# Expert weights of a routed FFN loaded in order of use, then as 4 MB doubles with 32 KB runs

## The edit

The two odd uses of slots go. The first 40 chunks are loaded one by one and in order of use through nine slots (`LINE`). After them the slots are four adjacent pairs (`DOUBLES`); the ninth, in `gates`, is no longer used. Two gate/up chunks become one load of 4 MB, in which each partition reads 32 KB in one run from HBM where it read 16 KB; the two down chunks of an expert stay two loads of 2 MB with a semaphore each, issued together. A double is issued when PE has read both chunks that were in it. The last expert goes one chunk at a time again, its last ones in halves. To make adjacent pairs, the six ring slots become one tensor, as do `reg_a` and `reg_b`, with the gathered tokens `xT` moved to the front. The first two chunks are issued as soon as the attention outputs are transposed, ahead of the wait for the last projection chunk.

```diff
 RING = 6
-LEAD = 20
 EXTRA = 3
+LINE = (7, 6, 4, 5, 0, 1, 8, 2, 3)
+SINGLES = 40
+DOUBLES = ((0, 1), (2, 3), (6, 7), (4, 5))
+PER = 6
...
-        slots = [r[:, :] for r in ring]
-        slots += [reg_b[:, 0:SLOT], gates[:, :, :].rearrange("p j s -> p (j s)"), reg_a[:, 0:SLOT]]
+        wide = [ring_all[:, i * SLOT:(i + 2) * SLOT] for i in range(0, RING, 2)]
+        wide.append(reg_ab[:, 2048:2048 + 2 * SLOT])
+        slots = [x[:, i * SLOT:(i + 1) * SLOT] for x in wide for i in range(2)]
+        slots.append(gates[:, :, :].rearrange("p j s -> p (j s)"))
...
+        def load_wide(eng, e, n):
+
+            m, w = n % 3, n % 4
+            if m < 2:
+                dst = wide[DOUBLES[w][0] // 2].rearrange("p (k c) -> p k c", k=4)
+                eng.dma_start(dst, gate_up_rows(e, 4 * m, 4)).then_inc(landed_wide[w], 16)
+            else:
+                for j, done in enumerate((landed_wide[w], landed_down[w])):
+                    eng.dma_start(slots[DOUBLES[w][j]].rearrange("p (b c) -> p b c", b=4), down_rows(e, j)).then_inc(done, 16)
+
+        def chunk_read(eng, t, c):
+
+            if c < 5:
+                eng.wait_ge((used, gu_ps, used, gu_ps, used)[c], t * (3, 2, 3, 2, 3)[c] + (1, 1, 2, 2, 3)[c])
+            else:
+                eng.wait_ge(dn_ps, t + 1)
+
+        def wide_read(eng, r, per, base, n):
+
+            chunk_read(eng, r * per + (base + n // 3), 2 * (n % 3) + 1)
...
+            sp.wait_ge(oT_ps, 2)
+            single(0)
+            single(1)
             in_chunk_read(sp, NIN - 1)
-            for c in range(2):
-                expert_load(sp, 0, c, False)
-            sp.wait_ge(oT_ps, 2)
-            expert_load(sp, 1, 0, True)
-
-            sp.wait_ge(gate_ps, NGB // 2)
             for t in range(TT):
                 sp.dma_start(xres[:, t, :], a["x"][0, t * P:(t + 1) * P, :]).then_inc(x2_in, 16)
+            single(2)
+            single(3)
             sp.wait_ge(br_ps, KB)
-            expert_load(sp, 0, 2, False)
-            expert_load(sp, 0, 3, False)
+            single(4)
+            single(5)
             sp.wait_ge(mT_ok, KB)
-            expert_load(sp, 1, 1, True)
-            expert_load(sp, 1, 2, True)
+            single(6)
             sp.wait_ge(wo_ps, 2 * TT)
-            expert_load(sp, 0, 4, False)
-            expert_load(sp, 0, 5, False)
...
-            with sp.Fori(0, LEAD // 2) as i:
-                for u in range(2):
-                    load_first(i * 2 + (u + 2), i * 2 + (u + 2), u == 1)
-                    load_last(i * 2 + (u + 1), i * 2 + (u + 1))
-
-            with sp.Fori(LEAD // 2, NE // 2 - 1) as i:
-                for u in range(2):
-                    load_last(i * 2 + (u + 1), i * 2 + (u + 1))
-                    load_first(i * 2 + (u + 2), i * 2 + (u + 2), u == 1)
-            load_last(NE - 1, NE - 1, 2)
+            single(7)
+            single(8)
+
+            for i in range(len(LINE), SINGLES):
+                chunk_read(sp, (i - len(LINE)) // PER, (i - len(LINE)) % PER)
+                single(i)
+
+            for n in range(8, 12):
+                i = max(i for i in range(SINGLES - len(LINE), SINGLES) if LINE[i % len(LINE)] in DOUBLES[n % 4])
+                chunk_read(sp, i // PER, i % PER)
+                load_wide(sp, GROUP + n // 3, n)
+
+            def wide_group(r, per, base, e, count=12):
+
+                for n in range(count):
+                    wide_read(sp, r, per, base if n >= 4 else base - GROUP, n - 4 if n >= 4 else n + 8)
+                    load_wide(sp, e + n // 3, n)
+
+            with sp.Fori(2, NE // GROUP - 1) as g:
+                wide_group(g, GROUP, 0, g * GROUP)
...
+            wide_group(behind, GROUP, 2 * GROUP, NE - GROUP, 9)
+            for c in range(PER):
+                n = 9 + c // 2
+                if c % 2 == 0:
+                    wide_read(sp, behind, GROUP, 2 * GROUP, n - 4)
+                load_single(sp, NE - 1, c, DOUBLES[n % 4][c % 2], c in (3, 5))
```

More of the change, by code:

```diff
@@ L171, in sb_split @@
             return t, nc.alloc_sbuf_tensor_at(name + "_r", [P, n], F32R, offset=nc.sbuf_base - 4 * n)
-        pairs_of = [sb_split(f"ring{i}", SLOT) for i in range(RING)]
-        ring = [x[0] for x in pairs_of]
-        ring_r = [x[1] for x in pairs_of]
+        ring_all, ring_all_r = sb_split("ring", RING * SLOT)
+        ring = [ring_all[:, i * SLOT:(i + 1) * SLOT] for i in range(RING)]
+        ring_r = [ring_all_r[:, i * SLOT:(i + 1) * SLOT] for i in range(RING)]
         ps = [ctx.enter_context(nc.psum_tensor(f"ps{i}", [P, 2 * BANK], F32)) for i in range(4)]
@@ L186, in build @@
         reg_t, hT_hi_f = sb_split("reg_t", KB * SEQ)
-        reg_a = sb("reg_a", [P, TT * QKW])
-        reg_b = sb("reg_b", [P, TT * QKW])
+        reg_ab = sb("reg_ab", [P, 2 * TT * QKW])
+        reg_a, reg_b = reg_ab[:, 0:TT * QKW], reg_ab[:, TT * QKW:2 * TT * QKW]
         vflat_t, vflat_r = sb_split("vals", TT * VW)
@@ L254, in build @@
         GW = GROUP * SLOTS
-        xT = [reg[:, SLOT:SLOT + 4 * GW].rearrange("p (k s) -> p k s", k=4) for reg in (reg_a, reg_b)]
+        xT = [reg_ab[:, i * 4 * GW:(i + 1) * 4 * GW].rearrange("p (k s) -> p k s", k=4) for i in range(2)]
         glu_g, glu_s = (reg_r[:, D + i * BANK:D + (i + 1) * BANK] for i in range(2))
@@ L323, in build @@
         landed = [sem(f"landed{i}") for i in range(RING + EXTRA)]
+        landed_wide, landed_down = ([sem(f"{n}{i}") for i in range(len(DOUBLES))] for n in ("landed_wide", "landed_down"))
         landed_half, landed_row = sem("landed_half"), sem("landed_row")
@@ L396, in chunk_of @@
             return slot[:, 0:KB * w].rearrange("p (k c) -> p k c", k=KB)
-        PER = 6
-        def eslot(c, odd):
-            return RING + c if odd and c < EXTRA else (n_pre + c) % RING
         w_in = a["w_in"][0]
-        def expert_load(eng, e, c, odd, parts=1):
-            slot, done = slots[eslot(c, odd)], landed[eslot(c, odd)]
-            if c < 4:
[L410 to L416, removed]
-            else:
[L419 to L425, removed]
@@ new lines, in gate_up_rows, with down_rows, load_single @@
+        def gate_up_rows(e, k, n):
+            return a["w_gate_up"][0][bass.ds(e, 1)].rearrange("o (p k) c -> p (o k) c", k=KB)[:, k:k + n, :]
+        def down_rows(e, j):
+            return a["w_down"][0][bass.ds(e, 1)].rearrange("o (n p b) c -> p (o n) b c", p=P, n=2)[:, j, :, :]
+        def load_single(eng, e, c, s, halved=False):
+            done = landed[s]
+            if c < 4:
+                dst, src = slots[s].rearrange("p (k c) -> p k c", k=2), gate_up_rows(e, 2 * c, 2)
+                half = landed_row
+            else:
+                dst, src = slots[s].rearrange("p (b c) -> p b c", b=4), down_rows(e, c - 4)
+                half = landed_half
+            n = dst.shape[1]
+            if halved:
+                eng.dma_start(dst[:, 0:n // 2, :], src[:, 0:n // 2, :]).then_inc(half, 16)
+                eng.dma_start(dst[:, n // 2:n, :], src[:, n // 2:n, :]).then_inc(done, 16)
+            else:
+                eng.dma_start(dst, src).then_inc(done, 16)
@@ new lines, in wide_read, with is_single, slot_of, single_uses @@
+        def wide_read(eng, r, per, base, n):
+            chunk_read(eng, r * per + (base + n // 3), 2 * (n % 3) + 1)
+        def is_single(g, u, c):
+            return type(g) is int and g * GROUP * PER + u * PER + c < SINGLES
+        def slot_of(g, u, c, final):
+            if is_single(g, u, c):
+                return LINE[(g * GROUP * PER + u * PER + c) % len(LINE)]
+            return DOUBLES[(3 * u + c // 2) % 4][c % 2]
+        def single_uses(s):
+            return len([i for i in range(SINGLES) if LINE[i % len(LINE)] == s])
@@ new lines, in wait_chunk @@
+        def wait_chunk(eng, g, u, c, behind):
+            final = behind is not None and u == GROUP - 1
+            n = 3 * u + c // 2
+            s = slot_of(g, u, c, final)
+            if is_single(g, u, c):
+                eng.wait_ge(landed[s], pre_land[s] + 16 * ((g * GROUP * PER + u * PER + c) // len(LINE) + 1))
+            elif final:
+                eng.wait_ge(landed[s], pre_land[s] + 16 * (single_uses(s) + 1))
+            else:
+                r, base = (g, 0) if behind is None else (behind, 2)
+                if c == 5:
+                    eng.wait_ge(landed_down[n % 4], r * 16 + (16 * base - (16 if n % 4 in (1, 2) else 0)))
+                elif c % 2 == 0:
+                    eng.wait_ge(landed_wide[n % 4], r * 48 + (48 * base + 16 * (n // 4 - 4)))
@@ L473, in _, with single @@
                              w.rearrange("(k p) c -> p k c", p=P)[:, b0:b0 + nb, :]).then_inc(landed[home(n)[0]], 16)
-            in_chunk_read(sp, NIN - 1)
-            for c in range(2):
-                expert_load(sp, 0, c, False)
-            sp.wait_ge(oT_ps, 2)
-            expert_load(sp, 1, 0, True)
-            sp.wait_ge(gate_ps, NGB // 2)
+            def single(i, halved=False):
```

(60 more changed lines are left out.)

## The program it belongs to

```python
def routed_ffn(h, w_router, b_router, w_gate_up, b_gate_up, w_down, b_down):
    logits = (xt @ w_router + b_router).astype(jnp.float32)
    top_v, top_i = lax.top_k(logits, TOP_K)
    gate = jax.nn.softmax(top_v, axis=-1)
    ...
    def expert_block(args):
        tok, e = args
        xb = x_pad[tok]
        gu = xb @ w_gate_up[e] + b_gate_up[e]
        g, u = gu[:, :D_FF_EXPERT], gu[:, D_FF_EXPERT:]
        g = jnp.minimum(g, SWIGLU_LIMIT)
        u = jnp.clip(u, -SWIGLU_LIMIT, SWIGLU_LIMIT)
        mid = (u + 1) * (g * jax.nn.sigmoid(SWIGLU_ALPHA * g))
        return mid @ w_down[e] + b_down[e]
    ...
    return y[:N].reshape(B, S, D)
```

## Baseline

| | |
|---|---|
| time, median of 3 | 1177.12 us (1175.6 to 1178.97) |
| the profiled execution's own time | 1174.79 us |
| its span in the profile | 1173.1 us |
| PE busy | 1087.6 us (93%) |
| DVE, ACT, POOL busy | 21%, 16%, 10% |
| expert chunk loads | 190 of 2048 KB, 4 halves of 1024 KB |
| read from HBM | 438.71 MB |

### Profiler output for the unedited kernel

How to read it: one execution, slowest core, us unless ns; L and a number is a source line. 1 busy time by engine, 2 the same in 40 slices (tenths; PEclk the granted TensorE clock), 3 DMA queues, 4 the chain that set the end, 5 groups by cost and what they waited for, 6 DMA issues and landing times.

```text
span 1173.1 us, 13254 instructions
## 1 busy us (share of the span) xinstructions
PE 1087.6 (93%) x5313; PEld 523.7 (45%) x5313; DVE 240.9 (21%) x413; ACT 188.5 (16%) x352; POOL 114.3 (10%) x210
## 2 busy tenths in 40 slices
PE   8999999999999988998899889888999998889887
PEld 7888989563334323433343233232433433233222
DVE  6558632150011101100010011100110100010001
ACT  5425533131001100100010001000101100010001
POOL 3110000201010001000100010001000110100000
PEclk9999999999999999999999999999999999999999
DMA  7754234959999999999999999999999999999996
GB/s 269 259 183 180 92 142 185 400 226 393 429 427 426 428 427 428 429 428 429 429 429 428 429 429 429 428 428 429 428 407 429 429 428 429 428 429 427 429 428 286
DMA packets 47855, 440.24 MB, mean 375 GB/s; under 512 B 5984, under 2 KB 8624, under 8 KB 22992
## 3 DMA queue, kind: packets, MB, share of 16 engines
q1 hardware_dynamic: 47168, 438.87, 89.9%
q10 hardware_dynamic: 656, 0.92, 0.2%
HBM read 438.71 MB, written 1.07 MB: 375 GB/s over the span
## 4 chain that ended last, share of the span: by engine, by line
PE 50%; DMA 37%; ACT 1%; issue 1%; DVE 0%; SPq 0%; DVEq 0%
DMA ring<-in_w_gate_up 34%; PE ps L1550 23%; PE ps L1575 9%; DMA reg_a<-in_w_gate_up 3%; PE ps L1259 3%; PE ps L1431 2%; PE ps L1584 2%; PE ps L1502 2%; PE ps L1390 2%; PE ps L1349 1%; PE ps L1324 1%; PE ps L1516 1%; PE ps L1336 1%; PE ps L1530 1%; ACT reg_r L791 0%
## 5 line engine op out<-in xcount | busy, mean ns | idle before, releaser
L1575 PE MATMUL ps<-ring,reg_r 128*64 128x512 f32 x1024 | 226.8, 594 | 9.6 <-ACT reg_r L791 9.6
L1550 PE MATMUL ps<-ring,reg_b 128*64 128x512 f32 x768 | 184.2, 628 | 45.6 <-DMA ring<-in_w_gate_up 45.6
L1155 DVE TENSOR_SCALAR reg_r<-ps 128x512 f32<-128x512 f32 x32 | 22.1, 692 | 750.5 <-PE ps L1550 750.5
L1575 PEld LDWEIGHTS ps<-ring,reg_r 128*64 128x64 f32 x1024 | 83.9, 137 | 130.3 <-issue 125.5
L1550 PEld LDWEIGHTS ps<-ring,reg_b 128*64 128x64 f32 x768 | 56.1, 144 | 169.0 <-issue 105.6
L1550 PE MATMUL ps<-ring,reg_a 128*64 128x512 f32 x512 | 114.1, 596 | 2.9 <-DMA ring<-in_w_gate_up 2.8
L786 ACT ACTIVATE reg_r<-reg_r 128x512 f32<-128x512 f32 x32 | 20.2, 630 | 474.7 <-DVE reg_r L1155 474.7
L620 POOL TENSOR_TENSOR vals_r<-halves,vals 128x128 fp32r<-128x128 f32 x31 | 12.4, 399 | 764.3 <-PE ps L1510 764.3
L1550 PEld LDWEIGHTS ps<-ring,reg_a 128*64 128x64 f32 x512 | 35.2, 137 | 73.0 <-issue 66.9
L1550 PE MATMUL ps<-gates,reg_a 128*64 128x512 f32 x256 | 57.8, 593 | 3.8 <-DMA gates<-in_w_gate_up 3.8
L1550 PE MATMUL ps<-reg_a,reg_b 128*64 128x512 f32 x256 | 57.9, 594 | 3.6 <-DMA reg_a<-in_w_gate_up 3.6
(11 more groups left out here) (221 smaller groups left out, 979.1 us busy)
## 6 DMA issues: line engine op xcount, KB each, us to landing
ring<-in_w_gate_up SPq DMA_DIRECT2D x79, 2048.0 KB, 23.8
ring<-in_w_down SPq DMA_DIRECT2D x63, 2048.0 KB, 21.5
reg_b<-in_w_gate_up SPq DMA_DIRECT2D x16, 2048.0 KB, 23.8
gates<-in_w_gate_up SPq DMA_DIRECT2D x16, 2048.0 KB, 25.6
reg_a<-in_w_gate_up SPq DMA_DIRECT2D x16, 2048.0 KB, 27.1
ring<-in_w_in SPq DMA_DIRECT2D x10, 2048.0 KB, 8.7
ring<-in_w_out SPq DMA_DIRECT2D x2, 2048.0 KB, 9.9
xres<-in_x SPq DMA_DIRECT2D x4, 512.0 KB, 12.9
```

What stands on the lines that cost most here:

```text
L1155: dve.tensor_scalar(glu_g, bank(4), LIMIT, None, ALU.min).then_inc(g_ok, 1)
L1550: mm = pe.matmul(bank(4 + w)[n * SLOTS:(n + 1) * SLOTS, :], xT[k // 4][:, k % 4, u * SLOTS:(u + 1) * SLOTS], slot[:, at_c:at_c + BANK], st ...
L1575: last = pe.matmul(bank(6)[n * SLOTS:(n + 1) * SLOTS, :], midT[:, b, j, :], slot[:, b * D + n * BANK:b * D + (n + 1) * BANK], start=(j == ...
```

## Measured

New time over old: 0.9971, so close to no change.

The changed kernel took 1173.60 us, median of 11 runs (1171.72 to 1175.49), beside 1177.12 us for the kernel before in the same rounds (11 runs). The ratio is 0.9971 with a 95% interval of 0.9961 to 0.9982: 3.4 us less, between 2.1 and 4.6. Built a second time it gave 1172.78 us beside 1177.06 (0.9969, 0.9956 to 0.9982).

The account below looks back on a forecast made before the run. From 264 us to the end the prediction took the DMA load queue as the bound. Removing the dip (1.7 us) and longer runs (7.4 us) took 9.1 us off 1177.1, so 1168, held at 1169 us, range 1160 to 1178.

Parts of the forecast that it names:

- the price of a run: Gate/up loads: each run costs some 19 ns beside its bytes, so 32 KB takes 1215 ns instead of 1234.
- within 0.3%: Whole kernel: the case of a time within 0.3% of the kernel before, chance 0.31.
- the term for the longer runs: 96 gate/up chunks of experts 7 to 30, 470 us: 32 KB runs 1.6% cheaper, 7.4 us off.
- the doubt: Cost of a run: the line may mix in start-up latency, or the engine may cut runs; so 1169 instead of 1168.
- The dip at the old switch of order: Around 855 us the rate drops to 357 GB/s for 10 us; 0.72 MB, 1.7 us, which go.
- Losing the ninth slot: Expert part: costs nothing; three doubles, 29 us of loads, stay queued or landed while PE reads one.
- the way to a slower end: After each gather PE falls behind, queue dry 1 us a group, runs no cheaper: 1181 us; slower 0.09.
- Earlier first loads: Attention part: their gain is off the path, slots full and queue idle before PE reads the first chunk.

Follow-up runs that it names:

- the run with slow loads: Against the changed kernel: 32 KB runs kept, each gate/up double loaded as two 2 MB loads by halves of the partitions, PE waiting for both; 1851.78 us.

## Review

### Why the prediction was partly right: the direction held, the price of a run was twice too high

The prediction said 1169 us, 1160 to 1178, faster. The measured 1173.6 lies in the range, but so does the 1177.1 of the kernel before, so that says little. The gain was 3.5 us and not 8. The interval of the ratio (0.9961 to 0.9982) leaves no doubt that there is a gain, but at 0.29% the gain lies just inside what the prediction called within 0.3%, to which it gave 0.31 against 0.60 for faster.

**The main cause of the gain is the longer run.** With gate/up loaded in the same doubles, order and moments but in runs of 16 KB, the kernel took 1176.57 us against 1172.78 with 32 KB in the same rounds, 3.8 of the 4.3 us by which the changed kernel beat the one before there. With runs of 8 KB and as many loads as with 16 it took 1183.67. In the steady part the queue moved 424, 428 and 430 GB/s with 8, 16 and 32 KB. That fits a fixed 9 to 10 ns for each run on its engine (8 to 10 by the means): 768 runs more for each engine cost 7.1 us, 384 fewer gave 3.8.

**The step that failed is the term for the longer runs.** The prediction drew a straight line from a stretch with 2 KB runs, early in the kernel (230 GB/s at a busy share of 0.66), to the steady part with 16 KB, got 19 ns for a run and 7.4 us for the change. The form was right and the price was double: 9.2 ns was measured, and 3.8 us. The early stretch was a poor anchor, as the trace of the kernel before shows. The queue was idle for a third of it, and the stretch holds the start of a burst, in which packets take long. Three rows of that trace, the start of a burst and two parts of the same stretch in which the queue is full:

```profile
80.00:82.00 2.00, 2.00 (x18) 1.96 (x17) 1.63 (x3) 1.04 (x1) 0.00 (x0) 1.00 0.26 22
83.00:86.50 3.50, 3.50 (x29) 3.42 (x29) 3.50 (x3) 0.45 (x2) 0.00 (x0) 1.00 1.04 404
88.50:92.00 3.50, 3.50 (x17) 2.92 (x16) 0.00 (x0) 3.31 (x1) 0.00 (x0) 1.00 1.05 403
```

The 2 KB packets that start from 80 to 82 us took 402 ns on average, those in the two full parts 85. With 404 / 1.04 and 403 / 1.05 GB/s a run of 2 KB takes 84 to 85 ns and not 94, and the same straight line to 617 ns for 16 KB leaves 8 to 9.5 ns for a run: 3.1 to 3.7 us for the change, near what came. The prediction named the doubt itself (latency of the start-up mixed into the cost of a run) and took 1 us off for it. A bound says the same: a 16 KB run takes 16384 B / (428 GB/s / 16) = 612.5 ns, and only what of it isn't bytes can be saved. With 9 to 10 ns taken off, 603 ns are left, 435 GB/s over 16 engines. The Trainium skill, DMA: Bandwidth & Descriptors, "Where 436 GB/s comes from", puts the ceiling of the 16 ports at 435.2 GB/s; the traces agree with it as what an endless run would reach. By an estimate from that ceiling 602.4 of the 612.5 ns are bytes, so about 10 ns were to be saved on each run dropped, 3.9 us in all.

**The dip at the old switch of order (1.7 us expected) is gone; by the rates it is worth about what was said, and the times don't settle it.** Before, the slice around 855 us has 407 GB/s; after, no slice from 300 to 1100 us is under 427. From 300 to 1140 us, in 42 windows of 20 us, the kernel before averages 427.5 GB/s and the new order with 16 KB runs 428.1: 0.15% of 840 us, 1.3 us. In time, the two kernels with the new order and 16 KB runs gave ratios of 0.9989 (0.9979 to 0.9999) and 0.9999 (0.9987 to 1.001) to the kernel before; 1.3 us is inside both intervals, and so, in the second, is nothing. Both kernels use eight slots where the one before used nine, so the times show the sum of the new order and the lost slot.

**Losing the ninth slot showed no cost.** The prediction held that three doubles, queued or landed, keep the queue fed while PE reads one. No slice from 300 to 1100 us is under 427 GB/s, so the way to a slower end (a queue that runs dry after gathers) did not come about. No run changed the number of slots alone.

**Earlier first loads gained nothing, as predicted.** The first load that waits for PE's reading was issued at 258.86 us before and 258.96 in the profile of the changed kernel built a second time (the second profile after). The old kernel and the new one start the bound part at the same time.

**What was left out is the end, and whether it costs anything is open.** From 300 to 1140 us the queue moved 429.9 GB/s in both profiles after, against 427.5 before: 0.57% of 840 us, 4.8 us. The timed gain was 3.5 us at first and 4.3 when the changed kernel was built and timed a second time (3.7 in both by the means, between 2.3 and 5.2), so up to about 1 us of the lead may be lost at the end. In the second profile after, counted from equal starts, the last packet of an expert load ends 2.4 us sooner than before (1160.4 against 1162.8 us) and the kernel 2.1 us. By the bytes still to come at 1155 us its queue was some 4 us ahead, and part of that goes as the queue empties. The last two columns are the busy share of the 16 DMA engines and GB/s; first two rows of the second profile after, then two of the one before:

```profile
1155.00:1156.00 1.00, 0.80 (x4) 0.32 (x2) 0.93 (x4) 0.00 (x0) 0.00 (x0) 1.00 0.76 320
1159.00:1160.00 1.00, 1.00 (x8) 0.38 (x6) 0.00 (x0) 0.00 (x0) 0.00 (x0) 1.00 0.06 25
```

```profile
1160.00:1161.00 1.00, 1.00 (x6) 0.29 (x4) 0.00 (x0) 0.00 (x0) 0.00 (x0) 1.00 0.83 344
1162.00:1163.00 1.00, 1.00 (x8) 0.34 (x6) 0.00 (x0) 0.00 (x0) 0.00 (x0) 1.00 0.12 49
```

After, the rate falls off over some 5 us, before over 2 to 3; why is open. PE changed as well. It waits for a load the last time at 1121.69 us, for a whole double of expert 30, and works from there through expert 31 to the end. Before, it waited 1.1 to 1.3 us at chunks of expert 31, the last time until 1148.42. Loading expert 30 by single chunks, each with a wait of its own, gave PE such waits back and no time (1173.04 against 1172.78), and with 16 KB runs a wait for each load instead of one for both brought none either (1177.16 against 1176.57). So PE's later start on a double is not shown to cost time. A gain of 3 us is ruled out; whether 1 us is there stays open, since runs of one kernel scatter by 2 to 5 us.

### What to carry to other kernels

Where a full DMA queue sets the time, longer runs pay a fixed amount for each run dropped (here 9 to 10 ns on its engine), so the gain halves with each doubling: 7.1 us from 8 to 16 KB, 3.8 us from 16 to 32, and by an estimate from these about 2 would be left for 64. Take that price from a stretch in which the queue is full, or from the distance to the rate that it approaches, and not from a stretch of bursts. A gain of the queue need not reach the end of the kernel in full, so look at how the queue empties and at what PE waits for last as well.

### What the runs showed of the hardware

- In full parts of the queue a packet of 2, 8, 16 and 32 KB took 85, 314, 615 and 1217 ns on its engine: nearly straight in the bytes. By these durations the fixed part of a packet is 13 ns between 8 and 32 KB, by the times of the kernels 8 to 10 ns.
- With gate/up loads going to 64 of the 128 partitions, one half after the other, a packet of 32 KB took 2437 ns instead of 1217, with the 16 engines at a busy share of about 1.00 all the same. The whole queue, down loads to all partitions among it, moved 200 to 248 GB/s in place of 430.
- TensorE's granted clock falls now and then, in other places from one execution to the next, and what the fall costs depends on the place. The windows view of two stretches, the changed kernel built again first, then the kernel with 16 KB runs and a wait for each:

```profile
270.00:280.00 10.00, 9.68 (x38) 3.80 (x36) 2.90 (x6) 1.29 (x3) 0.91 (x2) 1.00 0.98 385
280.00:290.00 10.00, 10.00 (x48) 3.64 (x46) 0.00 (x0) 0.87 (x2) 1.95 (x3) 1.00 0.93 354
```

```profile
270.00:280.00 10.00, 9.86 (x32) 3.56 (x28) 2.90 (x6) 1.40 (x3) 1.04 (x2) 0.78 1.00 385
280.00:290.00 10.00, 10.00 (x42) 3.40 (x40) 0.00 (x0) 0.87 (x2) 1.96 (x3) 0.88 0.68 262
```

  In the second the clock is 0.78 from 270 to 280 us, during the first expert, whose slots the queue is waiting for. PE had been busy for 69.4 of the 70 us before, but in the first it had been too, and there the clock stayed at 1.00, so the cause of the fall is not shown. The first down part takes 9.28 us instead of 7.09, the slots come free late, the queue idles (262 GB/s instead of 354), and about 2 us of loads are lost. In the steady part a fall of the clock did not slow the queue: from 500 to 1100 us the kernel with 16 KB runs moved 428 GB/s at a clock of 0.97, and the one that waits for each load 428 at 1.00. So where the clock falls can make executions of one kernel differ by more than half of what this change brought.
- In the run with slow loads PE was busy 2.08 of 10 us and its granted clock 0.51, about the lower of its two levels (1.2 of 2.4 GHz).
